# Two attention mixers: a pair's values grouped with the next pair's turning, in the free columns of the scores' banks

**Trace summary.** The page is one execution under the profiler, slowest core; times in us unless marked ns, Lnnn a source line. Parts: engine busy times, 40 slices in busy tenths (PEclk is TensorE's granted clock), DMA queues, the critical chain, the costliest instruction groups (busy, mean ns, idle before and its releaser), DMA issues.

```text
span 904.2 us, 18130 instructions
## 1 busy us (share of the span) xinstructions
PE 890.6 (99%) x6750; PEld 839.8 (93%) x6750; DVE 675.3 (75%) x1113; ACT 510.1 (56%) x755; POOL 120.8 (13%) x78
## 2 busy tenths in 40 slices
PE   8999999999999999999999999999999999999997
PEld 6977899999999999999999999999899999999996
DVE  5975797777777866889766686789787886668665
ACT  7355644434435645977555555567397756555552
POOL 1000000000000023002132230300120022324003
PEclk9999999999999999999999999999999999999999
DMA  8863275565564655435655555434434475565541
GB/s 314 327 225 109 73 243 180 182 203 173 180 202 147 201 194 165 140 118 187 201 180 176 189 182 186 149 133 140 131 106 145 145 221 187 170 201 175 173 139 47
DMA packets 44147, 156.82 MB, mean 173 GB/s; under 512 B 5082, under 2 KB 5573, under 8 KB 43973
## 3 DMA queue, kind: packets, MB, share of 16 engines
q1 hardware_dynamic: 42336, 152.17, 51.0%
q10 hardware_dynamic: 1317, 2.43, 0.7%
q0 software_dynamic: 448, 1.59, 0.5%
HBM read 155.11 MB, written 1.06 MB: 173 GB/s over the span
## 4 chain that ended last, share of the span: by engine, by line
PE 91%; DVE 5%; ACT 2%; issue 1%; DMA 1%; SPq 0%; POOL 0%; DVEq 0%; POOLq 0%; ACTq 0%
PE ps L401 21%; PE ps L403 21%; PE ps L402 21%; PE ps L444 5%; PE ps L446 5%; PE ps L445 5%; PE ps L524 1%; PE ps L548 1%; DVE w_lo L1394 1%; PE ps L414 1%; PE ps L421 1%; PE ps L415 1%; PE ps L526 1%; PE ps L525 1%; PE ps L845 1%
## 5 line engine op out<-in xcount | busy, mean ns | idle before, releaser
L401 PE MATMUL ps<-op_hi,w_hi 128*128 128x258 f32 (+1 forms) x1330 | 377.3, 284 | 1.3 <-DVE w_lo L1394 0.7
L403 PE MATMUL ps<-op_hi,w_lo 128*128 128x258 f32 (+1 forms) x1330 | 375.4, 282 | 0.0
L402 PE MATMUL ps<-op_lo,w_hi 128*128 128x258 f32 (+1 forms) x1330 | 374.8, 282 | 0.0
L1394 DVE TENSOR_TENSOR w_lo<-raw,w_hi 128x1024 fp32r<-128x1024 f32 x224 | 288.5, 1314 | 22.5 <-ACT w_hi L1017 19.9
L1017 ACT ACTIVATE w_hi<-raw 128x1024 fp32r<-128x1024 f32 x224 | 231.2, 1052 | 69.2 <-PE ps L403 35.6
L401 PEld LDWEIGHTS ps<-op_hi,w_hi 128*128 128x128 f32 x1330 | 251.2, 189 | 5.0 <-issue 1.9
L402 PEld LDWEIGHTS ps<-op_lo,w_hi 128*128 128x128 f32 x1330 | 251.7, 189 | 2.0
L403 PEld LDWEIGHTS ps<-op_hi,w_lo 128*128 128x128 f32 x1330 | 251.3, 189 | 0.0
L1010 ACT ACTIVATE w_hi<-raw 128x1024 fp32r<-128x1024 f32 x60 | 63.4, 1057 | 61.6 <-PE ps L403 31.4
L401 PE MATMUL ps<-mix_hi,w_hi 128*128 128x256 f32 x336 | 96.1, 286 | 1.0 <-DVE mix_lo L1559 1.0
L403 PE MATMUL ps<-mix_hi,w_lo 128*128 128x256 f32 x336 | 94.6, 281 | 0.0
(11 more groups left out here) (290 smaller groups left out, 1094.6 us busy)
## 6 DMA issues: line engine op xcount, KB each, us to landing
raw<-in_stream SPq DMA_DIRECT2D x284, 512.0 KB, 3.7
x<-in_x SPq DMA_DIRECT2D x4, 256.0 KB, 5.4
bias<-bias_rows POOLq DMA_DIRECT2D x1, 1024.0 KB, 8.6
work<-in_last_norm SPq DMA_DIRECT2D x1, 1024.0 KB, 5.7
result<-y SPq DMA_DIRECT2D x4, 256.0 KB, 2.0
y<-in_spans ACTq DMA_DIRECT2D x1, 640.0 KB
bias<-bias_rows POOLq DMA_DIRECT2D x1, 512.0 KB, 11.7
proj<-in_gmask ACTq DMA_DIRECT2D x1, 512.0 KB
```

What stands on the lines that cost most here:

```text
L401: pe.matmul(o, wh, xh, start=start, stop=False, **kw)
L402: pe.matmul(o, wh, xl, start=False, stop=False, **kw)
L403: return pe.matmul(o, wl, xh, start=False, stop=stop, **kw)
L1394: m = dve.tensor_tensor(w_lo[:, s, :], raw[:, s, :], fp(w_hi[:, s, :]), ALU.subtract)
```

**Old kernel.**

| what | value |
|---|---|
| time, median of 3 runs (lowest to highest) | 905.91 us (905.78 to 905.96) |
| the profiled execution's own time | 905.97 us |
| its span in the trace | 904.2 us |
| TensorE busy (PE) | 890.6 us, 99% of the span |
| VectorE busy (DVE) | 675.3 us, 75% |
| ScalarE busy (ACT) | 510.1 us, 56% |
| chain that ended last | PE 91%, DVE 5%, ACT 2%, issue 1%, DMA 1% |
| granted TensorE clock, mean of the core | 0.999 |

**Task.**

```
# first: 8 heads
l = einsum('qd,kd->qk', q, k) * 64 ** -0.5 + bias[rel_bucket(q_pos - k_pos)]
l = where(q_pos >= k_pos, l, -inf)
out = softmax(l) @ v                      # then concat with the pool mixer, @ w_out

# second: 8 heads, 2 kv heads, a sink in the sum
s = where((diff >= 0) & (diff < 128), einsum('qd,kd->qk', q, k) * 64 ** -0.5, -inf)
m = maximum(s.max(-1), sink)
p = exp(s - m);  p = p / (p.sum(-1) + exp(sink - m))
out = p @ v                               # then concat with the conv mixer, @ ev_w_out
```

**Modification.** The values of a pair are written to columns 384 to 512 of banks 4 and 5 (beside the scores) instead of banks 6 and 7 (beside the turned logits). TensorE's order changes with it: the values of pair 0 (and 4) come behind the scores of the last pair, and those of later pairs come behind the turning of the next pair, with no filler between. The turning waits for the copy of the turn before, no longer for a mix; the values wait for the last pair's shift (`pair_read`) and for the mix before. VectorE's order is changed: the scale of pair g + 2 comes earlier; the mix of pair g comes after one more split and ahead of the shift of pair g + 3; the scale of pair g + 3 and the mix of pair g + 1 come after the next split. One copy of ScalarE comes one split earlier. In the third attention a wait that was inside the turning stands ahead of it.

```diff
--- before.py
+++ after.py
@@ -645,25 +645,28 @@
                     m = pe.matmul(bank(4 + e, P, SEQ), q(e)[:, P:SEQ], k(e), start=True, stop=True)
                 m.then_inc(S["pair_scored"], 1)
 
-            def pair_turn(g, mixed):
+            def pair_turn(g):
 
                 pe.wait_ge(S["pair_scaled"], g + 1)
-                pe.wait_ge(S["mix_ready"], mixed)
+                if g:
+                    pe.wait_ge(S["pair_copied"], g)
                 for e in range(2):
                     for j in range(3):
                         m = pe.transpose(bank(6 + e, j * P, P), pair_logit[:, g % 2, e, j * P:j * P + P], ident[:])
                 m.then_inc(S["pair_turned"], 1)
 
-            def pair_values(g, v):
+            def pair_values(g, v, read, mixed):
 
                 pe.wait_ge(S["pair_copied"], g + 1)
+                pe.wait_ge(S["pair_read"], read)
+                pe.wait_ge(S["mix_ready"], mixed)
                 rows, t = (slice(0, 64), slice(64, 128)), pair_probT[:, g % 2]
                 for e in range(2):
-                    pe.matmul(ps[rows[e], 6, 384:512], v(e, 0), t[:, e, 0:P], start=True, stop=True, skip_group_check=True)
+                    pe.matmul(ps[rows[e], 4, 384:512], v(e, 0), t[:, e, 0:P], start=True, stop=True, skip_group_check=True)
                 for e in range(2):
-                    pe.matmul(ps[rows[e], 7, 384:512], v(e, 0), t[:, e, P:SEQ], start=True, stop=False, skip_group_check=True)
+                    pe.matmul(ps[rows[e], 5, 384:512], v(e, 0), t[:, e, P:SEQ], start=True, stop=False, skip_group_check=True)
                 for e in range(2):
-                    m = pe.matmul(ps[rows[e], 7, 384:512], v(e, 1), t[:, e, SEQ:384], start=False, stop=True,
+                    m = pe.matmul(ps[rows[e], 5, 384:512], v(e, 1), t[:, e, SEQ:384], start=False, stop=True,
                                   skip_group_check=True)
                 m.then_inc(S["pair_summed"], 1)
 
@@ -702,7 +705,7 @@
                 pair_scores(p, lambda e: proj[e * 64:e * 64 + 64, 4 + p, :], lambda e: proj[e * 64:e * 64 + 64, 8 + p, :])
 
             def moba_values(p):
-                pair_values(p, lambda e, t: vtok[:, t, p * P + e * 64:p * P + e * 64 + 64])
+                pair_values(p, lambda e, t: vtok[:, t, p * P + e * 64:p * P + e * 64 + 64], 4 if p else 3, 4 + p)
 
             for i in range(4):
                 if i == 3:
@@ -720,24 +723,22 @@
             moba_scores(1)
             row_filler(0, 4)
             pe.wait_ge(S["evac"], EV_IN + 14)
-            pair_turn(0, 4)
+            pair_turn(0)
             moba_scores(2)
             row_filler(1, 4)
+            row_filler(2, 4)
+            pair_turn(1)
+            moba_scores(3)
             moba_values(0)
-            row_filler(2, 4)
-            pair_turn(1, 5)
-            moba_scores(3)
             row_filler(3, 4)
+            pair_turn(2)
             moba_values(1)
-            row_filler(4, 5, 0)
-            pair_turn(2, 6)
-            row_filler(4, 5, 1)
+            row_filler(4, 5)
+            pair_turn(3)
             moba_values(2)
             row_filler(5, 6)
-            pair_turn(3, 7)
-            row_filler(6, 7, 0)
             moba_values(3)
-            row_filler(6, 7, 1)
+            row_filler(6, 7)
             row_filler(7, 8)
             turn_rows_apart()
             idle_turn(0)
@@ -773,7 +774,7 @@
                 pair_scores(4 + p, lambda e: proj[e * 64:e * 64 + 64, 12 + p, :], lambda e: swa_k[e * 64:e * 64 + 64, :])
 
             def swa_values(p):
-                pair_values(4 + p, lambda e, t: vtok[:, t, e * 64:e * 64 + 64])
+                pair_values(4 + p, lambda e, t: vtok[:, t, e * 64:e * 64 + 64], 8 if p else 7, 12 + p)
 
             pe.wait_ge(S["evac"], EV_EVEN + 17)
             swa_scores(0)
@@ -786,21 +787,21 @@
             swa_scores(1)
             mix_filler(1, 12)
             pe.wait_ge(S["evac"], EV_EVEN + 19)
-            pair_turn(4, 12)
+            pair_turn(4)
             swa_scores(2)
             mix_filler(2, 12)
+            mix_filler(3, 12, 0)
+            pair_turn(5)
+            swa_scores(3)
             swa_values(0)
-            mix_filler(3, 12, 0)
-            pair_turn(5, 13)
-            swa_scores(3)
             mix_filler(3, 12, 1)
+            pair_turn(6)
             swa_values(1)
             mix_filler(4, 13)
-            pair_turn(6, 14)
             mix_filler(5, 14, 0)
+            pair_turn(7)
             swa_values(2)
             mix_filler(5, 14, 1)
-            pair_turn(7, 15)
             mix_filler(6, 15, 0)
             swa_values(3)
             mix_filler(6, 15, 1)
@@ -977,11 +978,12 @@
             gla_filler(1, 18)
             mla_scores(1)
             gla_filler(2, 20)
-            pair_turn(8, 20)
+            pe.wait_ge(S["mix_ready"], 20)
+            pair_turn(8)
             gla_filler(3, 20, 0)
             mla_values(0)
             gla_filler(3, 20, 1)
-            pair_turn(9, 20)
+            pair_turn(9)
             mix_filler(4, 22)
             pe.wait_ge(S["mix_ready"], 22)
             mla_values(1)
@@ -1137,8 +1139,8 @@
                     step()
                     pair_copy(g + 2)
                 step()
-                step()
                 pair_copy(g + 3)
+                step()
                 step()
                 step()
 
@@ -1572,6 +1574,8 @@
                 dve.wait_ge(S["pair_scored"], g + 1)
                 if g >= 2:
                     dve.wait_ge(S["pair_turned"], g - 1)
+                if g in (3, 7):
+                    dve.wait_ge(S["pair_summed"], g - 2)
                 for b, cols in enumerate((slice(0, P), slice(P, 384))):
                     for e in range(2):
                         i = 2 * b + e
@@ -1611,7 +1615,7 @@
                 dve.wait_ge(S["pair_summed"], g + 1)
                 c = 4 + g % 4
                 hi, lo = (v[:, c, :].rearrange("p (t k) -> p t k", t=2) for v in (mix_hi, mix_lo))
-                src = ps[:, 6:8, 384:512][:, :, ::-1] if turned else ps[:, 6:8, 384:512]
+                src = ps[:, 4:6, 384:512][:, :, ::-1] if turned else ps[:, 4:6, 384:512]
                 chained(dve.tensor_copy(hi, src))
                 dve.tensor_tensor(lo, src, fp(hi), ALU.subtract).then_inc(S["mix_ready"], 1)
 
@@ -1623,18 +1627,15 @@
                 step()
                 pair_shift(g + 2, tile(2), sink)
                 pair_scale(g + 1, sink)
+                pair_scale(g + 2, sink)
+                step()
                 pair_mix(g, turned)
-                step()
                 pair_shift(g + 3, tile(3), sink)
-                pair_scale(g + 2, sink)
+                step()
+                pair_scale(g + 3, sink)
                 pair_mix(g + 1, turned)
-                if sink:
-                    pair_scale(g + 3, sink)
-                step()
-                if not sink:
-                    pair_scale(g + 3, sink)
+                step()
                 pair_mix(g + 2, turned)
-                step()
                 step()
                 pair_mix(g + 3, turned)
                 step()
```

More of the change, by code:

```diff
@@ L1139, in pair_attention @@
                 step()
+                pair_copy(g + 3)
                 step()
-                pair_copy(g + 3)
                 step()
@@ L1625, in pair_attention @@
                 pair_scale(g + 1, sink)
+                pair_scale(g + 2, sink)
+                step()
                 pair_mix(g, turned)
+                pair_shift(g + 3, tile(3), sink)
                 step()
-                pair_shift(g + 3, tile(3), sink)
-                pair_scale(g + 2, sink)
+                pair_scale(g + 3, sink)
                 pair_mix(g + 1, turned)
-                if sink:
-                    pair_scale(g + 3, sink)
                 step()
-                if not sink:
-                    pair_scale(g + 3, sink)
                 pair_mix(g + 2, turned)
-                step()
                 step()
```

**Effect.** Run time went up by 0.88%.

The changed kernel takes 913.93 us (median of 6 runs, 913.56 to 914.95) against 906.05 us (median of 6) for the kernel before: 7.9 us more, a ratio of 1.0088 with a 95% interval of 1.0076 to 1.0101. Its profiled span is 912.0 us against 904.2 us.

What follows compares the result with a forecast made beforehand. TensorE was taken to bound both mixers; 905.9 plus 5.7 us net in the second mixer (6.3 late, less 0.3 join and 0.34 wait) plus 0.3 in the first gave 911.9 us, range 909.2 to 914.6.

Steps and rivals of the forecast that it cites:

- The chain: Second mixer: last shift 386.9, exp 388.8, second pass 393.7, then split, scale, mix ending 397.0; half filler of chunk 5 6.3 us late.
- the join: Joining a values group to the scores saves part of its entry and exit: 0.3 us for each of two joins.
- the wait at the last turning: Second mixer: TensorE's only wait before, 0.34 us at 395.40, which the change removes.
- The first mixer: Single-pass splits there: 0.6 us of waiting for its last scale, less 0.3 us for its join.
- The other side: ScalarE's unit rounded before the exp, no mix waiting, six removed groups saving 0.3 us each: 903.8 us; faster given 0.04.

**Why the prediction was right in its cause and two microseconds short.**

**The main cause.** The change made the kernel 7.9 us slower (913.93 against 906.05 us) because of VectorE's new order in the second mixer. The mix of the second pair's values, which TensorE needs for its next piece of the output projection, was put behind the split of a weight unit; that split waits for ScalarE's second rounding pass, which ScalarE does only behind the last pair's exp. TensorE waited 4.9 us there, and then ran 3.8 us at a granted clock of 0.55. With that one split moved behind the mix the kernel took 907.56 us (the edited loop serves both mixers, and 0.5 us of the gain arose in the first); with ScalarE's two passes put ahead of the exp instead, in the second mixer alone, 908.20 us. The link can be cut at either end, and each time 5.7 to 6.4 of the 7.9 us come back. With the split ahead of the last shift moved out of the way as well it took 905.83 us.

**The chain was timed right.** The prediction added up shift, exp, two rounding passes, split, scale and mix from rows of the kernel before and had the mix end at 397.0 us and the piece of the output projection that needs it (the half filler of chunk 5) 6.3 us late, against where a joined group would have let it start. In the trace after it started at 397.65 instead of 390.97 us. The second mixer began 0.48 us later than before (its first turning at 376.69 against 376.21), so 6.2 us of that arose inside it; less its 0.3 us for the join, the prediction had 6.0. The links fit one by one: less the 0.48 us, the last shift started at 386.8 (predicted 386.9), the exp at 388.8 (388.8), the second pass ended at 393.7 (393.7) and the mix at 397.1 (397.0). VectorE stood idle 4.95 us ahead of a split that nothing needed yet, though the values for the mix behind it were through at about 389.7 and the exp for the scale at about 391.2. The Trainium skill's page "Trainium Architecture — The Big Picture", section "Inside one NeuronCore", says that each engine has its own instruction stream and that engines synchronize only through semaphores. The trace agrees: VectorE's wait for ScalarE's rounding became TensorE's wait of 4.9 us for the mix.

**What the sum left out: the clock.** The prediction let TensorE go on at its usual pace behind the wait. It did not. Behind 4.9 us of idling its granted clock was 0.55 of full speed for 3.8 us, three matmuls of 256 columns took 0.64 instead of 0.36 us, and six transposes up to the next group 1.19 instead of 0.75. With 18 unused matmuls in the wait the clock stayed at 1.00, the filler started at 397.48, and from there to the start of the last pair's values TensorE took 6.14 us instead of 7.67. So the clock cost about 1.5 us, most of the 2.0 us between the predicted 911.9 and the measured 913.93. (The time of that run was 912.06 us, 1.9 us less, but 0.2 us of it was there ahead of both mixers.) Of what is left, 0.14 us is the kernel before, which took 906.05 us over six runs and not the 905.91 that the sum started from; 0.19 us lay ahead of both mixers. The Trainium skill's page "TensorE: Matmul & The Clock Gate", Part 1, lists an idle state at 1.2 GHz and a busy one at 2.4 GHz for the array's clock. The trace agrees: a granted clock of 0.55 behind the wait against 1.00 ahead of it, and a pace that differs by 1.8 times.

**The join was sized too large.** The prediction took 0.3 us for each values group joined to the scores. These rows of TensorE's timeline show what it is in the second mixer, first before, then after:

```profile
380.63 0.28 PE L401 MATMUL ps<-mix_hi,w_hi 128*128 128x256 f32 x1
...
382.35 0.29 PE L401 MATMUL ps<-mix_hi,w_hi 128*128 128x256 f32 x1
...
383.42 0.82 PE L654 MATMUL ps<-ident,work 128*128 128x128 f32 x6
...
385.48 0.28 PE L401 MATMUL ps<-mix_hi,w_hi 128*128 128x256 f32 x1
```

```profile
382.85 0.82 PE L655 MATMUL ps<-ident,work 128*128 128x128 f32 x6
...
385.72 0.28 PE L401 MATMUL ps<-mix_hi,w_hi 128*128 128x256 f32 x1
```

Before, a lone values group of the second mixer cost 1.00 us of TensorE (it started at 381.09; the last step of the filler ahead of it started at 380.63 and the second step of the filler behind it at 382.35, 1.72 us apart, of which two steps of 0.36 us are the fillers' own). After, joined to the last scores, it added 0.81 us: from the turning ahead of the scores to the second step of the filler behind them it is 2.87 us (382.85 to 385.72) with the values and was 2.06 us (383.42 to 385.48) without. The gain is 0.19 us. Joined to a turning it gains nothing: in the first mixer the values start 0.75 us behind the turning's start (76.86 to 77.61), where a filler started after 0.57 us before (79.29 to 79.86), and joined they take as long as apart (2.35 us up to the second step of the filler behind them, against 1.35 and 1.00). In the second mixer's sum the smaller gain hardly shows, which is luck: the wait at the last turning, which the prediction took at 0.34 us, had held TensorE up by 0.49.

**The first mixer.** The estimate there was 0.6 us of waiting less 0.3 for the join, so 0.3 us. It became 0.30 us longer, but the parts were smaller than estimated: the last turning started 0.37 us later than the filler ahead of it would have let it (81.67 against 81.30; the profile lists 0.2 us of wait), its start behind that wait cost 0.14 more (0.89 us up to the values instead of 0.75), and the join gave back 0.19. That the sum fits so well is partly luck. The wait is short since the split there has one rounding pass and the last filler ahead of the turning covers most of the chain.

**The other side.** The prediction's strongest way to a faster kernel was that no mix waited and six separate groups were saved at 0.3 us each, 903.8 us. With both splits moved out of the way the waits were gone (0.2 us left) and the kernel took 905.83 us, a ratio of 0.9996 (0.9986 to 1.0006) to the kernel before. So TensorE's new order and the values' place in the scores' banks, taken together, give or cost nothing that the times can tell once VectorE's order suits them; the trace shows 0.2 us gained in the first mixer (28.05 us against 28.26 from its first turning to the first matmul behind it).

| what | us |
|---|---|
| first mixer longer (64.09 to 92.35 before, 64.28 to 92.84 after) | +0.3 |
| second mixer, first turning to the half filler (376.21 to 390.97, 376.69 to 397.65) | +6.2 |
| half filler to the start of the last pair's values, with the clock down (7.67; 6.11 with TensorE kept busy by 38 unused matmuls, 6.14 with 18) | +1.6 |
| wait at the last turning that is gone (it started 0.49 later than the filler ahead of it would have let it) | -0.5 |
| sum | +7.6 |

The spans differ by 7.8 us; 0.19 us of it was there already at the first mixer's first turning. Without the row of the clock the rows add up to 6.0 us, which is what the prediction had (5.7 in the second mixer and 0.3 in the first).

**What to carry to other kernels.**

Where an engine does helper work for later (here the splits of weight units) between pieces that another engine needs now, look at what each helper waits for: an engine that waits for a helper's input holds back everything behind it in its order, as VectorE did here for 4.95 us. Time a reordering by its longest chain through all engines, not by the engine whose groups it tidies. And where a new wait leaves TensorE idle, as here for 4.9 us, look at the granted clock behind it before calling the wait the whole loss.

**What the runs had that was not expected.**

The lower clock behind the wait: 0.55 granted from 397.6 to 401.4 us behind 4.9 us of idling, worth about 1.5 us. With waits of 0.8 us (the split moved) and 0.9 us (the rounding ahead) at the same place the granted clock stayed at 1.00.

A float32 matmul of 128 columns with 128 columns of weights took 0.22 us in a row of equal ones (38 in 8.5 us), shown as two rows of 0.11. The values' matmuls, with 64 columns of weights, came at half that, 0.11 us each (rows of four, which are two matmuls, start 0.22 us apart). Whether the two of a row overlap, or why else they come twice as fast, no run shows.
